# Encoder step with expert gathers: four groups of token tiles in place of three

## Chip, core and metric

The kernel runs on one core of a Trainium2 chip. The time is the device time of one execution in microseconds, from runs of the same inputs; lower is better.

## The reference

One layer of a streaming encoder for 1024 prompt tokens and 8 running streams of 16 tokens each, which together fill nine tiles of 128 tokens (0 to 7 prompt, 8 the sample tile). All in float32.

```python
h = rms_norm(x, norm1_g)
rq, rk, rv, rg, fq, fk, fv, logf = project(h, w_in, ...)   # 1024 -> 7 x 512 + 8 columns
ro, s_new = retention(rq, rk, rv, s0)                      # chunkwise recurrent, 8 heads of 64
fo = fox_prompt(fq, fk, fv, logf)                          # causal softmax attention, decay in the logits
   # sample tile: fox_sample over 256 cached frames + 16 new ones of each stream
x = x + combine(ro, rg, fo, ret_out_g, fox_out_g, w_out)   # per-head norms, gate, 1024 x 1024
x = x + peer(rms_norm(x, norm2_g), peer_wq, peer_keys, peer_u, peer_v)

def peer_tokens(x, wq, keys, u, v):
    q = (x @ wq)                                           # 1024 -> 2048
    s1, s2 = q . keys[0], q . keys[1]                      # 128 keys each, 8 heads
    e = the 16 best pairs of each head                     # 128 experts per token of 16384
    w = softmax(scores) * gelu(x . u[e])
    return sum(w * v[e])
```

Each token reads the rows of u and v of its 128 experts, 8 KB per expert.

## The kernel before

The last part of the kernel (`phase_tail`) is meant here; earlier parts project and attend for the first tiles and do the retention of some. In `phase_tail` the expert rows are gathered: for each of nine tiles 128 indirect DMAs on GpSimd (`gather`, line 1912), each bringing one expert of each of 128 tokens, 1 MB, into a ring of `NR = 9` buffers. The list of expert numbers must have been moved into place by ScalarE (`move_blocks`, line 1964, after `rexp`). VectorE forms the dot product of each gathered row with x (line 2836), ScalarE the tanh of gelu (line 2129), TensorE adds the weighted v rows into `yp` (line 2466) and gives four ring buffers back. So the engines work through 1152 gathers in the order of the tiles.

Between these, every engine does the front work of later tiles, in groups. `GROUPS = 3`, `GT = 3`: tiles 0 to 2, 3 to 5 and 6 to 8. A front consists of steps, each a tuple such as `("pmm", 0, j, half)`:
- `project` (`pload`, `phts`, `pmm`, `pact`, `psum`, `ppow`, `pnrm`, `pturn`): queries, keys and values of attention for the six tiles 3 to 8 (`LATE = TILES - GT`), all in the front of group 1. 18 units `pmm` (line 2292): three column blocks of c_win by six tiles. Results go to DRAM (`qts`, `kts`, `new_fox_k`, `new_fox_v`).
- `retain` (`lload`, `lhts`, `lmm` line 2234, `lrot` line 2680, `lval` line 2008, `lout` line 2263, `lup`, `lret`): retention of tiles 3, 4, 5 in group 1 and 6, 7 in group 2 (`RETAINED`). `lval` of group 1 waits for `rexp` and `rgate` of tile 2, since the memory is shared with the choice of experts. Group 2 loads the transposed tiles 6 and 7 once more in `lhts`.
- sample attention (`sload`, `sprep`, `skeys` line 2331, `sscore`, `snorm`, `sback` line 2374): in group 2, for tile 8, over the caches.
- `load`, `loadk`, `decay`, `foxs`, `foxp`, `foxq`, `foxv`, `fout`: attention of the group's prompt tiles, head by head.
- `hload`, `wload`, then `hsq` to `hxt`: output projection with w_out (eight chunks of 512 KB), residual, second norm; x1 is stored.
- routing: `rq` (line 2414, c_wq in four blocks `qload`, `hadd`, `rload`), `rturn`, `rscore` (keys in four blocks), `rtop`; four blocks for each tile, so twelve for a group of three.
- the choice (a second thread): `rcand`, `rexp`, `rgate`, `rmove` of each tile. `rexp` and `rmove` bring the list and the gates into place (line 1964 for both).

`front_steps` lists the steps with estimated costs and what each needs. `deal` plays them against the stream of gathers and fixes for every engine ahead of which gather (or fourth one) a step stands: `due[engine][n]`. The program of each engine is in that order. SyncE issues all loads and stores of the fronts in such an order; the 16 DMA engines serve these and GpSimd's gathers.

The order of groups is also the order of lists: tile 3's first gather needs group 1's whole front up to the choice of tile 3, tile 6's that of group 2.

Of the kernel before, what the change touches and what calls it, by code (L numbers as in the profile page):

```python
# [16 lines left out]
P = 128  # L17
D = 1024
# [14 lines left out]
def emit(nc, a):  # L33

    ctx = ExitStack()
    with ctx:
# [889 lines left out]
        GROUPS = 3  # L926
        GT = TILES // GROUPS
# [3 lines left out]
        def tiles_of(g):  # L931

            return [t for t in range(GT * g, GT * g + GT) if t < PT]

        FOX = [(g, h, t) for g in range(GROUPS) for h in range(NH) for t in tiles_of(g)]
        FIRST = [FOX.index((g, 0, GT * g)) for g in range(GROUPS)] + [len(FOX)]
# [4 lines left out]
        LATE = TILES - GT  # L941
        NKEPT = {g: sum(len(RETAINED[x]) for x in RETAINED if x < g) for g in RETAINED}
        PJ = 3 * LATE

# [4 lines left out]
        def front_steps():  # L949
# [14 lines left out]
            def project(start):  # L964

                add(rest, ("pload", 0, 0), sp=(bulk((2.1, 16), (1.6, 4)), ("pe", ("rq", 0, 9, 1)), ("dve", ("rcand", 0, 0, CANDH - 1))))
                add(rest, ("pload", 0, 1), sp=(bulk((2.1, 16), (0.5, 2)), ("pe", ("rq", 0, 11, 1))))
                add(rest, ("phts", 0, 1), sp=(bulk((1.6, 4)), *start))
                for j in range(PJ + 3):
                    if j < PJ:  # L970
                        q = j // LATE
                        used = ("dve", ("pnrm", 0, j)) if q < 2 else ("act", ("pact", 0, j))
                        part = [("sp", ("phts", 0, 1))] if j == GT else []
                        add(rest, ("pmm", 0, j, 0), pe=(3.8, ("sp", ("pload", 0, q)), *part, *bank("AB"[j % 2], *used)))
                        add(rest, ("pmm", 0, j, 1), pe=(3.8,))
                    if j == LATE:
                        add(rest, ("pload", 0, 2), sp=(bulk((2.1, 16)), ("pe", ("pmm", 0, LATE - 1, 1))))
                    if j == 2 * LATE:
                        add(rest, ("lload", 1, 0), sp=(bulk((2.1, 16)), ("pe", ("pmm", 0, 2 * LATE - 1, 1))))
                    if 1 <= j <= PJ:  # L980
                        m = j - 1
                        old = [("dve", ("psum", 0, m - 2))] if 2 <= m < 2 * LATE else []
                        old += [("pe", ("pturn", 0, min(m - 2, 2 * LATE - 1)))] if m >= 2 * LATE else []
                        old += [("sp", ("pnrm" if m - 2 < 2 * LATE else "pact", 0, m - 2))] if m >= 2 * LATE else []
                        add(rest, ("pact", 0, m), sp=(bulk((0.26 if m >= 2 * LATE else 0.0, 2)), ("act", ("pact", 0, m))), act=(0.7, ("pe", ("pmm", 0, m, 1)), *old))
                        if m < 2 * LATE:
                            old = [("pool", ("ppow", 0, m - 2))] if m >= 2 else []
                            add(rest, ("psum", 0, m), dve=(0.7, ("act", ("pact", 0, m)), *old))
                            old = [("dve", ("pnrm", 0, m - 2))] if m >= 2 else []
                            add(rest, ("ppow", 0, m), pool=(2.5, ("dve", ("psum", 0, m)), *old))  # L990
                            old = [("pe", ("pturn", 0, m - 2))] if m >= 2 else []
                            old += [("sp", ("pnrm", 0, m - 2))] if m >= LATE + 2 else []
                            old += [("sp", ("pload", 0, 1))] if m == 0 else []
                            add(rest, ("pnrm", 0, m), dve=(1.3, ("pool", ("ppow", 0, m)), *old), sp=(bulk((0.26 if m >= LATE else 0.0, 2)), ("dve", ("pnrm", 0, m))))
                    if 2 <= j <= 2 * LATE + 1:
                        m = j - 2
                        old = [("sp", ("pturn", 0, m - 2))] if m >= 2 else []
                        add(rest, ("pturn", 0, m), pe=(0.75, ("dve", ("pnrm", 0, m)), *bank("CD"[m % 2], "act", ("pturn", 0, m))),
                            act=(0.7, ("pe", ("pturn", 0, m)), *old), sp=(bulk((0.26, 0.5)), ("act", ("pturn", 0, m))))

            def retain(g, routed):

                NL = len(RETAINED[g])
                n, NJ = 4 * GT, 4 * NL
                chosen = [("act", ("rexp", 0, GT - 1)), ("dve", ("rgate", 0, GT - 1))] if g == 1 else []
                if g == 1:
                    before = [None, ("pe", ("pmm", 0, PJ - 1, 1))]
                    clear = [("dve", ("pnrm", 0, 2 * LATE - 1))]
                else:
                    before = [("pe", ("rq", g - 1, 2 * GT - 1, 1)), ("pe", ("rq", g - 1, 3 * GT - 1, 1))]  # L1010
                    clear = [("pe", ("rq", g - 1, n - 1, 1))]
                if g == 2:
                    add(rest, ("lload", g, 0), sp=(bulk((2.1, 16)), before[0]))
                add(rest, ("lload", g, 1), sp=(bulk((2.1, 16)), before[1]))
                add(rest, ("lhts", g), sp=(bulk((0.52 * NL if g == 2 else 0.0, 4), (0.1, 0.25), (0.26, 2)), *clear))
                for j in range(NJ + 1):
                    if j < NJ:
                        q = j // NL
                        used = ("dve", ("lrot", g, j)) if q < 2 else ("act", ("lval", g, j)) if q == 2 else ("dve", ("lgate", g, j))
                        add(rest, ("lmm", g, j, 0), pe=(3.8, ("sp", ("lload", g, q)), *([("sp", ("lhts", g))] if g == 2 else []), *bank("AB"[j % 2], *used)))  # L1020
# [6 lines left out]
                    if 0 <= m < 2 * NL:  # L1027
                        late = [] if m else routed if g == 1 else [("pe", ("rscore", g - 1, n - 1))]
# [13 lines left out]
                    if 0 <= i < NL:  # L1042
                        add(rest, ("lsc", g, i), pe=(1.4, ("act", ("lturn", g, NL + i)), *bank("CD", "dve", ("lsc", g, i))),
                            dve=(1.5, ("pe", ("lsc", g, i))))
                if g == 1:
                    add(rest, ("loadk", g), sp=(bulk((0.26 * 2 * GT, 4)), ("pe", ("lmm", g, NJ - 1, 1))))
                    add(rest, ("loadv", g), sp=(bulk((0.26 * 4, 2)), ("dve", ("lmul", g, NJ - 1))))
# [13 lines left out]
            def fox(g, n):  # L1061
                _, h, t = FOX[n]
                if t == GT * g and h >= 1:
# [5 lines left out]
                wait = [("sp", ("load", g)), ("sp", ("loadk", g)), ("dve", ("rgate", g - 1, GT - 1))] if g and n == FIRST[g] else []  # L1069
# [33 lines left out]
            for g in range(GROUPS):  # L1103
                lo, hi, nt = FIRST[g], FIRST[g + 1], len(tiles_of(g))
                routed = [("pe", ("rscore", g - 1, 4 * GT - 1))] if g else []
                if g == 1:
                    project(routed + [("dve", ("rtop", 0, 4 * GT - 1, 4))])
                    routed = [("sp", ("pact", 0, PJ - 1)), ("sp", ("pturn", 0, 2 * LATE - 1)), ("sp", ("pnrm", 0, 2 * LATE - 1))]
# [4 lines left out]
                if nt < GT:  # L1113
# [33 lines left out]
                full = ("dve", ("fout", g, PAIRS - 1))  # L1147
                add(rest, ("hload", g), sp=(bulk((3.7, 4)) if g else bulk((1.6, 4)), full))
                for i in range(GT):
# [9 lines left out]
                def out_step(step):  # L1159
# [3 lines left out]
                    elif kind == "t":  # L1163
# [3 lines left out]
                        if g and i == GT - 1:  # L1167
                            add(rest, ("qload", g), sp=(bulk((2.1, 16), (0.26, 2)), ("pe", ("hturn", g, i))))
                    elif kind == "m":
# [3 lines left out]
                        weight = ("sp", ("hload", g) if half or g == 0 else ("wload", g, PAIRS - 1))  # L1173
                        add(rest, ("hmm", g, i, q),
                            pe=(3.8, ("act", ("hturn", g, i)), weight, *held))
                    elif kind == "a":
                        turned = [("pe", ("hxt", g, 1))] if g and i == GT - 1 else []
                        add(rest, ("hadd", g, i), dve=(1.5, ("pe", ("hmm", g, i, 3))), act=(1.2, ("dve", ("hadd", g, i))),
                            sp=(bulk((4.2 if g and i == GT - 1 else 0.0, 16), (0.8 if i == (GT - 1 if g else 0) else 0.52, 4)), ("dve", ("hadd", g, i)), ("pe", ("hmm", g, i, 3)), *turned))
# [11 lines left out]
                n = 4 * GT  # L1191
# [14 lines left out]
                def score_keys(i):  # L1206
                    old = [("dve", ("rtop", g, i - 2, 4))] if i >= 2 else []
                    b = block_of(g, i)[0]
                    keys = ("sp", ("hadd", g, GT - 1 if g else 0) if g == 0 or b == 1 else (("qload", g), None, ("rload", g, 1), ("rkeys", g))[b])
# [4 lines left out]
                for i in range(n + 1):  # L1214
                    if i < n:
                        b = block_of(g, i)[0]
                        if g and i == GT + 1:
                            add(rest, ("rload", g, 1), sp=(bulk((2.1, 16), (0.26, 2)), ("pe", ("rscore", g, GT - 1))))
                        if g and i == 2 * GT + 1:
                            add(rest, ("rkeys", g), sp=(bulk((0.26, 2)), ("pe", ("rscore", g, 2 * GT - 1))))  # L1220
                        data = ("sp", ("hload", g) if g == 0 else (("qload", g), ("hadd", g, GT - 1), ("hadd", g, GT - 1), ("rload", g, 1))[b])
# [1770 lines left out]
```

## Time and profile before

| | us |
|---|---|
| median of 3 runs | 3685.2 |
| lowest, highest | 3684.13, 3697.69 |
| the profiled execution | 3679.3 |
| span of the profile | 3677.5 |
| PE busy | 2333.5 (63%) |
| DVE busy | 2423.8 (66%) |
| POOL busy | 1396.9 (38%) |
| ACT busy | 494.2 (13%) |
| indirect gathers' queue | 1208.03 MB, 79.8% of 16 engines' span |
| queue of the other DMAs | 147.32 MB, 10.7% |

PE is TensorE, DVE VectorE, ACT ScalarE, POOL GpSimd, SP SyncE. Times are microseconds unless marked ns. The profile is one execution; DMA shares are the mean busy share of 16 DMA engines (a little over 1 comes from how packets are timed). A waiting time is put down to what came last, and can name a stand-in: TensorE at line 2466 gives a ring buffer back after VectorE and the gather before it.

### The profile page before, as it was taken

The page shows a single profiled execution, that of the slowest core. Times are in us where ns is not written, and L with a number is a line of the kernel's source. Part 1 is how long each engine was busy: PE and PEld are TensorE (multiplying, and loading weights), DVE is VectorE, ACT ScalarE, POOL GpSimd, SP SyncE. Part 2 cuts the span into 40 slices and gives each one's busy share as a digit, 9 for nine tenths or more (in the row PEclk, how much of TensorE's full clock was granted, in tenths as well). Part 3 has the DMA queues.
Part 4 walks back from the last instruction along what each step waited for, and adds up shares of the span by engine and source line. Part 5 has one row for each costly group of instructions (what it writes and reads, how often), then busy time and mean ns, then how long its engine had stood idle before and what let it go on. Part 6 is the DMA issues. An engine that isn't in the chain of part 4 may idle for free.

```text
span 3677.5 us, 32189 instructions
## 1 busy us (share of the span) xinstructions
PE 2333.5 (63%) x10543; PEld 921.9 (25%) x10543; DVE 2423.8 (66%) x6345; ACT 494.2 (13%) x1368; POOL 1396.9 (38%) x1276
## 2 busy tenths in 40 slices
PE   7997887878767678766366676877343343334333
PEld 3544433322333233222133243332000000000000
DVE  3232578986666658889855566588988565565555
ACT  1113211111022211111021121111111000000000
POOL 0010035533434433424333344434444444444443
PEclk9999999989778889986666688998566576556565
DMA  3145289999999999989999999999999999999999
GB/s 145 41 143 199 102 355 405 362 419 402 390 393 405 418 406 412 413 329 402 398 414 399 395 415 420 411 411 409 416 405 418 420 416 421 412 422 420 418 417 372
DMA packets 227334, 1357.99 MB, mean 369 GB/s; under 512 B 34320, under 2 KB 53656, under 8 KB 76000
## 3 DMA queue, kind: packets, MB, share of 16 engines
q0 software_dynamic: 165888, 1208.03, 79.8%
q1 hardware_dynamic: 60992, 147.32, 10.7%
q8 instruction: 84, 1.38, 0.1%
q10 hardware_dynamic: 288, 0.59, 0.1%
q14 instruction: 82, 0.67, 0.0%
HBM read 1331.00 MB, written 24.85 MB: 369 GB/s over the span
## 4 chain that ended last, share of the span: by engine, by line
DMA 38%; PE 23%; DVE 15%; POOL 9%; issue 6%; ACT 1%; DVEq 0%; POOLq 0%; ACTq 0%
DMA M<-in_peer_uv,M 38%; PE yp L2466 12%; POOL M L1912 8%; DVE M L2836 6%; PE ab L2414 2%; PE ab L2234 1%; PE ab L2177 1%; DVE exg L2853 1%; DVE strips L2858 1%; PE d L2212 1%; PE ef L2448 1%; DVE gel L2845 1%; PE d L2393 1%; DVE gel L2847 1%; PE c L2200 1%
## 5 line engine op out<-in xcount | busy, mean ns | idle before, releaser
L1912 POOL DMA_INDIRECT M<-in_peer_uv,M x1152 | 1294.3, 1124 | 1820.8 <-PE yp L2466 1463.6
L2836 DVE SCALAR_TENSOR_TENSOR M<-M 128x1024 f32<-128x1024 f32 x1152 | 1408.0, 1225 | 791.5 <-DMA M<-in_peer_uv,M 757.5
L2466 PE MATMUL yp<-M,strips 128*32 128x512 f32 x4608 | 854.8, 880 | 1090.8 <-DVE strips L2858 1041.2
L2466 PEld LDWEIGHTS yp<-M,strips 128*32 128x32 f32 x4608 | 154.3, 141 | 1663.4 <-DVE strips L2858 1268.7
L2129 ACT ACTIVATE gel<-gel 128x4 f32<-128x4 f32 x288 | 59.2, 205 | 1995.8 <-DVE gel L2847 1977.8
L2414 PE MATMUL ab<-M 128*128 128x512 f32 x576 | 264.0, 607 | 4.1 <-ACT M L2083 4.1
L2234 PE MATMUL ab<-M 128*128 128x512 f32 x320 | 152.3, 627 | 18.6 <-DVEq L2684 18.6
L2414 PEld LDWEIGHTS ab<-M 128*128 128x128 f32 x576 | 107.3, 194 | 149.9 <-issue 145.4
L2292 PE MATMUL ab<-M 128*128 128x512 f32 x288 | 132.9, 613 | 9.9 <-DVEq L2632 9.9
L434 PE MATMUL z<-M 128*128 128x512 f32 x272 | 120.6, 600 | 0.9 <-PEq L105 0.9
L2651 DVE CUSTOM_DVE_ANT_0 M<-ab,M 128x896 f32<-128x896 f32 (+6 forms) x64 | 48.3, 755 | 83.5 <-PE ab L2178 67.1
L2858 DVE SCALAR_TENSOR_TENSOR strips<-gel,exg 128x128 f32<-128x128 f32 x288 | 84.0, 292 | 24.6 <-ACT gel L2129 13.4
L2200 PE MATMUL c<-ident,M 128*128 128x128 f32 x288 | 55.5, 307 | 65.0 <-ACT M L1950 46.9
L2836 DVE DVE_READ_ACCUMULATOR M<-M 128x1 f32 x1152 | 94.6, 82 | 0.0
L2853 DVE TENSOR_TENSOR exg<-e,gel 128x128 f32<-128x128 f32 x288 | 84.0, 292 | 10.0
L2234 PEld LDWEIGHTS ab<-M 128*128 128x128 f32 x320 | 62.0, 201 | 109.3 <-issue 103.7
L2212 PE MATMUL d<-M 128*64 128x128 f32 x576 | 86.7, 302 | 0.4 <-ACT M L1958 0.4
L2177 PE MATMUL ab<-M 64*128 64x512 f32 (+3 forms) x192 | 85.5, 555 | 2.4 <-DVE mins L2651 2.4
L2448 PE MATMUL ef<-M,ident 128*32 128x512 f32 x576 | 76.0, 657 | 13.9 <-ACT M L2125 13.7
L2292 PEld LDWEIGHTS ab<-M 128*128 128x128 f32 x288 | 54.5, 196 | 87.4 <-issue 87.3
L2212 PEld LDWEIGHTS d<-M 128*64 128x64 f32 x576 | 70.2, 151 | 18.4 <-issue 14.7
L1937 ACT ACTIVATE M<-M,mins 128x896 f32<-128x896 f32 (+6 forms) x64 | 49.6, 775 | 136.2 <-DVE mins L2651 129.9
(305 smaller groups left out, 2506.7 us busy)
## 6 DMA issues: line engine op xcount, KB each, us to landing
M<-in_c_win SPq DMA_DIRECT2D x17, 2048.0 KB, 11.1
M<-in_c_wq SPq DMA_DIRECT2D x12, 2048.0 KB, 11.8
M<-in_peer_uv,M POOLq DMA_INDIRECT x1152
M<-in_w_out SPq DMA_DIRECT2D x24, 512.0 KB, 9.9
M<-in_x_prompt SPq DMA_DIRECT2D x16, 512.0 KB, 11.2
x_scratch<-M SPq DMA_DIRECT2D x9, 512.0 KB
M<-x_scratch SPq DMA_DIRECT2D x9, 512.0 KB
M<-hts_scratch SPq DMA_DIRECT2D x8, 512.0 KB, 10.2
```

The costliest lines, as they stand in the source:

```text
L434: last = nc.tensor.matmul(z[n % 3][:, :], hT[:, k, t * P:(t + 1) * P], wbuf[:, slot(gi), k, :], start=(k == 0), stop=(k == KC - 1))
L1912: nc.gpsimd.indirect_dma_start(ring[n % NR], None, a["peer_uv"], bass.IndirectOffsetOnAxis(ap=idxH[:, t % 6, s // 4, s % 4:s % 4 + 1], axis=0)
L2177: nc.tensor.matmul(s[:, c:c + w], rows_q[b0:b0 + 64, r], rows_k[b0:b0 + 64, r, c:c + w], start=True, stop=c + w < width)
L2212: last = nc.tensor.matmul(Dk[b0:b0 + 64, 0:P], (vg if g else vn)[:, j, h * HD:(h + 1) * HD], pT[:, n % 2, j, :], start=(j == 0), stop=(j = ...
L2234: last = nc.tensor.matmul(half_ab[j % 2], l_h[i][:, k, :], pw[q % 2][:, k, :], start=(k == 0), stop=(k == KC - 1))
L2292: last = nc.tensor.matmul(half_ab[j % 2], hTl[i][:, k, :], f_pw(q)[:, k, :], start=(k == 0), stop=(k == KC - 1))
L2414: last = nc.tensor.matmul(half_ab[i % 2], xT[:, tt, k, :], wq(g, b)[:, k, :], start=(k == 0), stop=(k == KC - 1))
L2448: last = nc.tensor.matmul(EF[32 * b:32 * b + 32, half, :], ident[:, 32 * j:32 * j + 32], xb[:, 512 * half:512 * half + 512], start=True, s ...
L2466: last = nc.tensor.matmul(yp[32 * j:32 * j + 32, 512 * c:512 * c + 512], strips[:, n % 2, j, :], ring[(4 * n + j) % NR][:, D + 512 * c:D + ...
L2836: nc.vector.scalar_tensor_tensor(out=row, in0=row, scalar=1.0, in1=xrep[:, s % 4, :], op0=ALU.mult, op1=ALU.mult, accum_out=dots[:, t % 2, ...
L2853: link(nc.vector.tensor_tensor(exg[:, :, :], bc(e32[:, :].unsqueeze(1), [P, 4, 32]), bc(g[:, 3, :].unsqueeze(2), [P, 4, 32]), ALU.mult))
L2858: nc.vector.scalar_tensor_tensor(out=strips[:, n % 2], in0=bc(g[:, 2, :].unsqueeze(2), [P, 4, 32]), scalar=1.0, in1=exg[:, :, :], op0=ALU. ...
```

## The change

Four groups in place of three: tiles 0 to 2, 3 to 5, 6 and 7, and the sample tile 8 alone. `GT` stays 3 as the size of the first; offsets use `G0[g]`, sizes `NG[g]`, and the group of a tile `OF[t]`.

Attention projection is split by group (`PROJECTED`): tiles 3 to 5 in group 1's front, 6 to 8 at the beginning of group 2's. So `LATE` is 3, a pass has nine units instead of 18, and c_win's three blocks and the two gains are loaded in each pass. The transposed tiles of a pass (`l_h`) serve the retention after it too, so group 2's `lhts` loads none. The step `phts` is gone. Counters of projection run on from the first pass to the second; VectorE's first `lrot` of either group waits until the stores of its projection have landed, and the first two `pnrm` of the second pass for the last stores of values of the first.

Sample attention is in group 3 (`SG`), with the output projection and the routing of tile 8. Group 3 has no prompt tiles, so no `load` and no `wload`: `hload` brings all eight chunks of w_out. It loads the four blocks of c_wq and the four of keys like every group. `loadk` of group 2 needs only retention's last projection unit now, and `load` its last `lout`. SyncE's `hadd` of a group's last tile waits for `hs_done` of the same tile instead of `xt_mm`. The output steps of groups of one and two tiles have orders of their own. `keys2`, `l_o` and `l_sq` of group 2 lie elsewhere in memory.

The core of the diff (index changes alone are left out):

```diff
-        GROUPS = 3
-        GT = TILES // GROUPS
+        GROUP = [[0, 1, 2], [3, 4, 5], [6, 7], [8]]
+        GROUPS, GT = len(GROUP), len(GROUP[0])
+        G0, NG = [x[0] for x in GROUP] + [TILES], [len(x) for x in GROUP]
+        OF = {t: g for g in range(GROUPS) for t in GROUP[g]}
+        SG = OF[ST]
...
-        LATE = TILES - GT
+        PROJECTED = {1: [3, 4, 5], 2: [6, 7, 8]}
+        LATE = GT
...
-            def project(start):
-
-                add(rest, ("pload", 0, 0), sp=(bulk((2.1, 16), (1.6, 4)), ("pe", ("rq", 0, 9, 1)), ("dve", ("rcand", 0, 0, CANDH - 1))))
-                add(rest, ("pload", 0, 1), sp=(bulk((2.1, 16), (0.5, 2)), ("pe", ("rq", 0, 11, 1))))
-                add(rest, ("phts", 0, 1), sp=(bulk((1.6, 4)), *start))
+            def project(g):
+
+                if g == 1:
+                    add(rest, ("pload", g, 0), sp=(bulk((2.1, 16), (1.6, 4)), ("pe", ("rq", 0, 9, 1)), ("dve", ("rcand", 0, 0, CANDH - 1))))
+                    add(rest, ("pload", g, 1), sp=(bulk((2.1, 16), (0.5, 2)), ("pe", ("rq", 0, 11, 1))))
+                else:
+                    n = 4 * NG[g - 1]
+                    add(rest, ("pload", g, 0), sp=(bulk((2.1, 16)), ("pe", ("rq", g - 1, n - NG[g - 1] - 1, 1))))
+                    add(rest, ("pload", g, 1), sp=(bulk((1.6, 4), (2.1, 16), (0.5, 2)), ("pe", ("rscore", g - 1, n - 1))))
                 for j in range(PJ + 3):
                     if j < PJ:
                         q = j // LATE
...
+                        add(rest, ("pmm", g, j, 0), pe=(3.8, ("sp", ("pload", g, max(q, g - 1))), *bank("AB"[j % 2], *used)))
+                        add(rest, ("pmm", g, j, 1), pe=(3.8,))
...
-                if g == 2:
-                    add(rest, ("lload", g, 0), sp=(bulk((2.1, 16)), before[0]))
-                add(rest, ("lload", g, 1), sp=(bulk((2.1, 16)), before[1]))
-                add(rest, ("lhts", g), sp=(bulk((0.52 * NL if g == 2 else 0.0, 4), (0.1, 0.25), (0.26, 2)), *clear))
+                add(rest, ("lload", g, 1), sp=(bulk((2.1, 16)), ("pe", ("pmm", g, PJ - 1, 1))))
...
+                add(rest, ("loadk", g), sp=(bulk((0.26 * (tiles_of(g)[-1] + 1), 4)), ("pe", ("lmm", g, NJ - 1, 1))))
...
-                    project(routed + [("dve", ("rtop", 0, 4 * GT - 1, 4))])
-                    routed = [("sp", ("pact", 0, PJ - 1)), ("sp", ("pturn", 0, 2 * LATE - 1)), ("sp", ("pnrm", 0, 2 * LATE - 1))]
+                routed = [("pe", ("rscore", g - 1, 4 * NG[g - 1] - 1))] if g else []
+                if g in PROJECTED:
+                    project(g)
+                    routed = [("sp", ("pact", g, PJ - 1)), ("sp", ("pturn", g, 2 * LATE - 1)), ("sp", ("pnrm", g, 2 * LATE - 1))]
...
-                if nt < GT:
+                if g == SG:
...
-                    routed = [("act", ("sback", g))]
-                if g == 2:
-                    add(rest, ("loadk", g), sp=(bulk((0.26 * (GT * g + nt), 4)), *routed))
-                add(rest, ("load", g), sp=(bulk((0.4, 2)) if g == 0 else bulk((0.8, 1.5), (0.26 * 2, 2)) if g == 1 else bulk((1.6, 2), (0.26 * (GT * g + nt), 2)),
-                                           *([("pe", ("lout", g, last))] if g == 1 else routed)))
-                if g:
-                    spread_decay(g, 0, *(routed if g == 1 else ()))
+                if g == 0:
+                    add(rest, ("load", g), sp=(bulk((0.4, 2)),))
+                elif nt:
+                    add(rest, ("load", g), sp=(bulk((0.8, 1.5), (0.26 * (2 if g == 1 else 8), 2)), ("pe", ("lout", g, last))))
+                    spread_decay(g, 0, *routed)
                     spread_decay(g, 1)
...
+                full = ("dve", ("fout", g, PAIRS - 1)) if nt else ("act", ("sback", g))
+                add(rest, ("hload", g), sp=(bulk((0.52 * NG[g] + (0 if g == 0 else 2.1 if nt else 4.2), 4)), full))
+                for i in range(NG[g]):
                     old = [("dve", ("hsum", g, i - 1))] if i else []
                     add(rest, ("hsq", g, i), act=(0.8, full, *old))
...
-                    "n0 t0 n1 m00 t1 n2 m01 m02 m03 a0 m10 t2 x0 m11 m12 b0 m13 a1 m20 x1 m21 b1 m22 m23 a2 x2", "")
+                    (None, "n0 t0 m00 m01 m02 m03 a0 x0 b0", "n0 t0 n1 m00 m01 t1 m02 m03 a0 m10 x0 m11 m12 b0 m13 a1 x1",
+                     "n0 t0 n1 m00 t1 n2 m01 m02 m03 a0 m10 t2 x0 m11 m12 b0 m13 a1 m20 x1 m21 b1 m22 m23 a2 x2")[NG[g]], "")
...
+                        if q == 1 and g > 1:
+                            sp.wait_ge(s_mm, 4 * G0[g])
+                            load_hT(g)
...
-                            for i, t in enumerate(late):
-                                sp.dma_start(l_h[i].rearrange("p k n -> p (k n)"), a["hts"][t]).then_inc(lh_in, 16)
...
+                        sp.wait_ge(s_mm, 4 * G0[g])
+                        sp.wait_ge(lst_out, 32)
+                        sp.dma_start(mix[:, 0, 0:GW], a["rets"][ST]).then_inc(mix_in, 16)
...
-                        sp.wait_ge(ofin, 4 * g + 4)
+                        sp.wait_ge(ofin, 4 * min(g + 1, SG))
                         if g == 1:
                             sp.wait_ge(lbd_out, 16)
+                        if g == SG:
+                            sp.wait_ge(fT_ev, 1)
                         if g:
-                            load_wout(g, range(4, KC))
-                        for i in range(GT):
-                            t = GT * g + i
+                            load_wout(g, range(0 if g == SG else 4, KC))
+                        for t in GROUP[g]:
...
-                        if m == 0 and g == 1:
+                        if m == 0:
                             for b in range(2):
-                                dve.wait_ge(pt_out[b], 16 * LATE)
-                                dve.wait_ge(pk_out[b], 8 * LATE)
-                                dve.wait_ge(pv_out[b], 8 * LATE)
+                                dve.wait_ge(pt_out[b], 16 * g * LATE)
+                                dve.wait_ge(pk_out[b], 16 * g * KOUT[b])
+                                dve.wait_ge(pv_out[b], 16 * g * VOUT[b])
```

## Rows read from the trace of the kernel before

**Rows 1.** Page, part 2: DMA busy tenths and GB/s in 40 slices
```profile
DMA  3145289999999999989999999999999999999999
GB/s 145 41 143 199 102 355 405 362 419 402 390 393 405 418 406 412 413 329 402 398 414 399 395 415 420 411 411 409 416 405 418 420 416 421 412 422 420 418 417 372
```
**Rows 2.** Source view, line 1912: ns min/median/max, first and last start; idle us, times
```profile
L1912 POOL DMA_INDIRECT M<-in_peer_uv,M x1152: 932/948/2017, 440.7 to 3658.4; - x192
...
  PE yp L2466: 1463.6, 265
...
  ACT M L1964: 46.3, 7
```
**Rows 3.** Windows: length, PE, PEld, DVE, ACT, POOL busy, PEclk, DMA share, GB/s
```profile
3013.29:3336.86 323.57, 121.02 (x592) 21.30 (x592) 191.72 (x419) 11.16 (x40) 141.73 (x129) 0.62 1.01 418
480.00:3658.00 3178.00, 1906.46 (x8887) 714.82 (x8885) 2248.52 (x5884) 388.69 (x1112) 1346.72 (x1204) 0.75 0.99 407
```
**Rows 4.** DMA queues, 3013.29 to 3336.86: packets, MB, share of 16 engines
```profile
q0 software_dynamic: 18402, 134.00, 100.1%
```
**Rows 5.** DMA queues, 1360 to 1590
```profile
q1 hardware_dynamic: 2277, 14.20, 14.9%
```
**Rows 6.** Windows of three stretches with idle DMA engines, columns as in rows 3
```profile
645.00:660.00 15.00, 14.19 (x48) 5.91 (x47) 12.38 (x24) 4.79 (x20) 7.13 (x7) 1.00 0.32 128
...
1595.00:1615.00 20.00, 6.03 (x40) 1.12 (x32) 17.51 (x42) 6.17 (x21) 2.04 (x3) 0.76 0.08 24
...
2080.00:2085.00 5.00, 2.89 (x17) 1.11 (x9) 2.42 (x5) 1.28 (x3) 3.18 (x4) 1.00 0.51 154
```
**Rows 7.** Timeline of POOL between tiles 2 and 3: start, us, idle before
```profile
1582.66 1.31 POOL L1912 DMA_INDIRECT M<-in_peer_uv,M  x1 [0.30 <-issue]
1612.35 0.94 POOL L1912 DMA_INDIRECT M<-in_peer_uv,M  x1 [28.38 <-ACT M L1964]
```
**Rows 8.** DMA issues, whole span: count, KB each, median us to landing
```profile
M<-in_c_win SPq DMA_DIRECT2D x17, 2048.0 KB, 11.1
M<-in_c_wq SPq DMA_DIRECT2D x12, 2048.0 KB, 11.8
...
M<-in_w_out SPq DMA_DIRECT2D x24, 512.0 KB, 9.9
...
M<-hts_scratch SPq DMA_DIRECT2D x8, 512.0 KB, 10.2
...
M<-in_keys_t SPq DMA_DIRECT2D x12, 256.0 KB, 11.9
...
kts_scratch<-M SPq DMA_DIRECT2D x9, 256.0 KB, 16.5
...
M<-qts_scratch SPq DMA_DIRECT2D x2, 768.0 KB, 25.7
...
M<-in_fox_qn_g SPq DMA_DIRECT2D x2, 256.0 KB, 8.9
```
**Rows 9.** Source view, line 2292 (projection units), columns as in rows 2
```profile
L2292 PE MATMUL ab<-M x288: 592/592/1192, 560.9 to 789.1; 128*128 128x512 f32 x144
```
**Rows 10.** Timeline of ACT: gates of tile 2 moved, retention's first value copy
```profile
831.32 4.31 ACT L1964 COPY M<-gate 32x32 f32<-32x32 f32 x16
...
897.31 0.59 ACT L2008 COPY M<-ab 128x512 f32<-128x512 f32 x1
```
**Rows 11.** Source view: lines 2263 and 2374, and line 2414 from 2300 to 2600
```profile
L2263 PE MATMUL ab<-M x80: 275/421/476, 962.3 to 1709.4; 128*128 128x64 f32 x80
L2374 PE MATMUL ab<-ident,M x4: 421/421/474, 1996.4 to 1997.1; 128*128 128x128 f32 x4
L2414 PE MATMUL ab<-M x192: 592/592/1223, 2376.0 to 2547.9; 128*128 128x512 f32 x192
```
**Rows 12.** Source view of line 1964, 2500 to 2900, and POOL's timeline at tile 6
```profile
L1964 ACT CAST M<-M x48: 231/244/250, 2637.3 to 2850.0; 32x32 int32<-32x32 f32 x48
2686.41 0.95 POOL L1912 DMA_INDIRECT M<-in_peer_uv,M  x1 [0.30 <-issue]
```

More of the change, by code:

```diff
@@ L931, in tiles_of @@
         def tiles_of(g):
-            return [t for t in range(GT * g, GT * g + GT) if t < PT]
+            return [t for t in GROUP[g] if t < PT]
         FOX = [(g, h, t) for g in range(GROUPS) for h in range(NH) for t in tiles_of(g)]
-        FIRST = [FOX.index((g, 0, GT * g)) for g in range(GROUPS)] + [len(FOX)]
+        FIRST = [sum(x[0] < g for x in FOX) for g in range(GROUPS + 1)]
         WIDE = [sum(t >= 4 for _, _, t in FOX[:n]) for n in range(len(FOX) + 1)]
@@ L940, in emit @@
         PAIRED = 84
-        LATE = TILES - GT
+        PROJECTED = {1: [3, 4, 5], 2: [6, 7, 8]}
+        LATE = GT
         NKEPT = {g: sum(len(RETAINED[x]) for x in RETAINED if x < g) for g in RETAINED}
         PJ = 3 * LATE
+        KOUT, VOUT = ([sum((o + f) % 2 == b for f in range(LATE)) for b in range(2)] for o in (LATE, 0))
         def bulk(*parts):
@@ L971, in project @@
                         q = j // LATE
[L972 to L975, printed above, removed]
+                        used = ("dve", ("pnrm", g, j)) if q < 2 else ("act", ("pact", g, j))
+                        add(rest, ("pmm", g, j, 0), pe=(3.8, ("sp", ("pload", g, max(q, g - 1))), *bank("AB"[j % 2], *used)))
@@ L988, in project @@
[L988 to L993, printed above, removed]
@@ L1068, in fox @@
                         add(rest, ("decay", g, h + 1), sp=(bulk((0.2, 2)), ("dve", ("foxs", g, last))))
-                wait = [("sp", ("load", g)), ("sp", ("loadk", g)), ("dve", ("rgate", g - 1, GT - 1))] if g and n == FIRST[g] else []
+                wait = [("sp", ("load", g)), ("sp", ("loadk", g)), ("dve", ("rgate", g - 1, NG[g - 1] - 1))] if g and n == FIRST[g] else []
                 old = [("act", ("foxs", g, n - 2))] if n - 2 >= FIRST[g] else []
@@ L1249, in front_steps @@
                             out_step(step)
-                for i in range(GT):
+                for i in range(NG[g]):
                     if g == 0 and i == 0:
@@ L1535, in phase_tail @@
             oh0 = M[:, 35840:36864].rearrange("p (k j) -> p k j", j=TOPK)
-            keys2 = [four(M[:, 38400:38912]), four(S[:, 6144:6656])]
+            keys2 = [four(M[:, 38400:38912]), four(spare[:, GW + D:])]
             keys4 = [M[:, o:o + 1024].rearrange("p (s i n) -> p s i n", s=2, i=4) for o in (37888, 34304)]
@@ L1622, in load_keys, with load_hT @@
                         sp.dma_start(keysT(g, b), a["keys_t"][:, 4 * b:4 * b + 4, :]).then_inc(key_in[b], 16)
-                def load_hT(part):
-                    for i in range(GT * part, GT * part + GT):
-                        sp.dma_start(hTl[i].rearrange("p k n -> p (k n)"), a["hts"][GT + i]).then_inc(ph_in[part], 16)
+                def load_hT(g):
+                    for i, t in enumerate(PROJECTED[g]):
+                        sp.dma_start(l_h[i].rearrange("p k n -> p (k n)"), a["hts"][t]).then_inc(ph_in, 16)
                 def load_wout(g, chunks=range(KC)):
```

351 lines of the change are left out of this document (160 added, 191 removed).

## The prediction

> **What bounds the kernel now.** I read the page first, the row of DMA tenths and of GB/s [rows 1]. From the sixth of the 40 slices on it stands at 9 almost throughout, with 390 to 420 GB/s, and one slice falls to 329 GB/s with a 7. So from about 480 us to the end the sixteen DMA engines are busy. What they carry are the expert gathers: 1152 instructions of line 1912, from 440.7 to 3658.4 us [rows 2]. GpSimd, which issues them, is itself mostly idle: it waits 1463.6 us for TensorE to give ring buffers back, and 46.3 us for a list of experts (line 1964) [rows 2].
>
> A wait for a ring buffer could mean a slow consumer, so the windows come next. The first row of [rows 3] is the stretch in which tile 7 is gathered, 3013.29 to 3336.86. No front work is left there: VectorE is busy 192 of 323.57 us and TensorE 121, at a granted clock of 0.62, while the DMA share is 1.01 at 418 GB/s. The buffers come back late because they fill late. TensorE's clock is in no term of what follows. The second row, of the whole stretch from 480 to 3658 says the same: DMA share 0.99. The chain on the page (38% gathers, 23% TensorE) follows one path through a ring and is no argument against that.
>
> So the time is a sum: the bytes moved after about 480 us, times the DMA time of a byte, plus the stretches in which the DMA engines stand still. Price of a megabyte: in the tile-7 stretch the gathers' queue moved 134.00 MB in 100.1% of 323.57 us, 2.42 us per MB [rows 4]. Between 1360 and 1590, where weight loads of SyncE run beside gathers, the loads' queue moved 14.20 MB in 14.9% of 230 us, 34.3 us, again 2.41 us per MB [rows 5]. A load costs the stream what a gather of its size costs.
>
> Where the engines stand still: of the five largest stretches three stand in [rows 6]. Idle share times length gives 0.68 x 15 = 10.2 us (645 to 660), 0.37 x 10 = 3.7 (825 to 835), 0.92 x 20 = 18.4 (1595 to 1615), 2.6 (1950) and 2.5 (2080), 37.4 us together. The third is the one that the change can reach: the last gather of tile 2 is issued at 1582.66, the first of tile 3 at 1612.35, after 28.38 us of waiting for the list of tile 3 to be moved (line 1964) [rows 7].
>
> **The change, part by part.**
>
> 1. Bytes, counted from the issue sizes [rows 8]. Added by a fourth group, which needs all of its weights once more: four loads of c_wq (12 for three groups now) 8192 KB, eight of w_out (24 now) 4096 KB, four of the keys (12 now) 1024 KB. Added by the second projection pass: three loads of c_win 6144 KB and its two gains 512 KB. Gone: before, six transposed tiles were loaded for the projection and two of them again for retention (8 issues); now three and three serve both, 1024 KB less. The queries of the third group no longer bring the sample tile, 256 KB less. Sum 18688 KB = 19.14 MB. Loads of x, caches, keys and values, and all stores, are the same in number.
> 2. Their price. All of it falls after 1500 us, where the share is 1.00 or more outside the named stretches: 13.6 MB of it even later than 2300, in the stretches of tiles 6 and 7, which are now pure gathering. 19.14 x 2.42 = 46.3 us, on the path in full. From the other side: at the mean of the whole stretch, 407 GB/s [rows 3], it is 47.0 us; nothing, if it all fell into idle time, which the idle sum of 37.4 us doesn't allow even in principle. I take 46.3. The Trainium skill ("DMA: Bandwidth & Descriptors", Specifications) gives an HBM limit of about 358 GB/s for a core; by it the same bytes would be 53.5 us (an estimate). The trace doesn't agree: 418 GB/s [rows 3].
> 3. What group 1's front loses. Its projection was 18 units (six tiles, three column blocks), each two halves of eight instructions, x288 in all, from 560.9 to 789.1 [rows 9] and a last one of some 4 us: 232 / 18 = 12.9 us a unit. Nine go to the next front: up to 116 us earlier. But the value copies of retention wait for the list and gates of tile 2, whose second move starts at 831.32, while the first value copy is at 897.31 [rows 10]. So the front can gain no more than 66 us, less the VectorE work that now runs ahead of that list; I take 55. From there to the list of tile 3 nothing is changed. The list, ready at 1612 now, then comes at about 1556, and it is wanted at some 1584: 28 us to spare. The stretch of 18.4 us closes. Bounds: 0 (if the shift were under some 10 us, which no row suggests) and 18.4.
> 4. What group 2's front gets. It gains nine projection units, 9 x 12.9 = 116 us, and loses the whole sample attention, from retention's last output product at 1709.4 to its turn back at 1996.4, 287 us [rows 11], and a third of output projection and routing: twelve routing blocks between 2376.0 and 2548, 14.3 us each, four fewer, 57 us [rows 11]. Its list for tile 6 is moved from 2637.3 now, 49 us ahead of the first gather of tile 6 at 2686.41 [rows 12]. Afterwards: 2637 - 55 + 116 - 287 - 57 = about 2355. Cover of 330 us; costed at nothing.
> 5. The new front of tile 8: 287 us of sample attention, an output projection of one tile, four routing blocks at 14.3 and a list, together some 500 us from about 2330, so ready by about 2850. Tile 8's first gather is at 3336.86 now. The work moves into a stretch in which VectorE is busy 59% and TensorE 37% [rows 3]. Costed at nothing but its bytes. If that cover were gone, every microsecond of lateness would cost one.
> 6. Added waits. On VectorE, retention's first rotation in group 2 now waits until the projected queries, keys and values have landed in DRAM; queued behind it on VectorE are the dot products of line 2836, and behind these TensorE and the ring. Group 1 has the same wait now, at line 2680. The keys' stores land after 16.5 us in the median [rows 8]; the ring of nine buffers holds 9 x 2.53 = 23 us of gathers (323.57 / 128 = 2.53). So 0 to 16.5, and I take 0, since the ring is the longer of the two. The waits of ScalarE and SyncE on the same counters stand behind the same stores. On SyncE the fourth group's loads are queued ahead of the x rows of the next tile; these are loaded a tile ahead. On GpSimd the small power operations of projection move between gathers of a later tile, which have idle time of the ring before them.
> 7. Small dips of 2.5 us, as at 2080 [rows 6], come with the phases of each front. A front more gives a few, less what group 2 loses: 0 to 6, I take 2.
>
> Sum, against the profiled execution: 3679.3 + 46.3 - 18.4 + 2 = 3709. That execution lies 5.9 below the median of the runs, 3685.2, so the median to expect is 3715; I write 3714, about 0.8% slower.
>
> **Rivals.**
>
> *The loads are hidden (the other side).* Mechanism: a load that nobody waits for takes only idle DMA time. Then only the closed stretch is left: 3685.2 - 18.4 = 3667, faster by 0.5%. It decides as soon as the DMA share in the stretch of tiles 6 to 8 leaves room: 13.6 MB would need 33 us of room there. For it: the new front has over 400 us of slack. Against: a share of 1.01 there [rows 3], and the loads beside gathers at full price [rows 5]. The Trainium skill ("Trainium Kernel Development and Optimization", Best Practices) advises to overlap DMA with compute; taken as a promise that overlapped loads are free it would give this time, and rows 5 speak against it. Chance 4%.
>
> *More idle time closes.* With half the projection gone from the stretch in which VectorE is busiest (tile 1 and 2's lists), the stalls at 645 and 825 could close too: 13.9 us more, 3700, within 0.5%. Against: at 12.9 us a unit from 560.9 on, only the first seven of the units have run before 655, and nine stay in this front, so that stretch sees the same work. It needs the order dealt out for tile 0's second half to be changed. Chance 12%.
>
> *The stretch at 1595 doesn't close*, because the front of group 1 is held by something other than projection (VectorE is busy 17.5 of 20 us there [rows 6]), or group 2's loads and steps, now due earlier, press on tile 3's list: 3714 + 18 = 3732. It decides if the list of tile 3 isn't at least 28 us earlier. Chance 11%.
>
> *A wait takes its place:* the landing wait of step 6, at its full 16.5 us: 3730. Chance 5%.
>
> **How the numbers follow.** The forecast itself, 3714 within about 10, has 68%. The range goes from 3694 (the second rival, with its own scatter) to 3735 (third and fourth). A measurement of this kernel tells about 0.5% from no change, 18 us: below 3667 counts as faster, above 3704 as slower. Faster: the first rival, 4%. Same: the second, 12%, and the low edge of the forecast, 7%. Slower: the rest, 77%.
>
> **What would show it.** Right: DMA issues of c_wq x16, w_out x32, c_win x20; megabytes of the hardware queue up by 19; no GpSimd wait for line 1964 at tile 3; in the stretches of tiles 6 and 7 a share of 1.01 still, but longer by 13.6 x 2.42 = 33 us together. Group 1's value copy at about 840. Wrong: a share well under 1 at tiles 3, 6 or 8, a first gather of tile 6 or 8 that waits for its list, VectorE idle before retention's first rotation, or a tile 6 or 7 that takes the loads without becoming longer.

## Result, and the profile after

| | before | after |
|---|---|---|
| median | 3685.2 | 3710.7 |
| lowest to highest | 3677.6 to 3697.7 (7 runs) | 3699.6 to 3724.9 (7 runs) |
| profiled execution | 3679.3 | 3713.85 |
| ratio, 95% interval | | 1.0067 (1.0048 to 1.0085) |

Slower by 25.5 us in the medians, 0.7%; the forecast was 3714. The page of the changed kernel, parts 2 and 3: the slice with 329 GB/s [rows 1] is gone (its digit in the row of tenths is an 8; the prediction calls it a 7), the gathers' queue carries what it did, and the queue of the other DMAs 166.46 MB where it had 147.32.

```profile
DMA  3145289999999999999999999999999999999998
GB/s 144 41 142 197 103 350 401 391 393 402 387 401 405 414 408 413 404 408 415 414 401 418 412 412 380 404 419 396 415 406 421 421 417 419 417 420 418 420 417 372
...
q0 software_dynamic: 165888, 1208.03, 79.1%
q1 hardware_dynamic: 63728, 166.46, 11.8%
```

The difference is 19.14 MB, the figure of the forecast. Its DMA issues, against [rows 8]:

```profile
M<-in_c_win SPq DMA_DIRECT2D x20, 2048.0 KB, 11.8
M<-in_c_wq SPq DMA_DIRECT2D x16, 2048.0 KB, 13.7
...
M<-in_w_out SPq DMA_DIRECT2D x32, 512.0 KB, 11.6
...
M<-in_keys_t SPq DMA_DIRECT2D x16, 256.0 KB, 8.2
```

Where the time went is best read from the first gather of each third tile. The starts of gathers 0, 384 and 768 and of the last one cut each kernel into three stretches; they are the windows below, first of the kernel before, then of the changed one (length, busy times of PE, PEld, DVE, ACT, POOL, granted clock, DMA share, GB/s).

```profile
440.73:1612.35 1171.62, 883.59 (x3896) 370.26 (x3894) 866.71 (x2454) 193.21 (x520) 479.19 (x432) 0.87 0.96 393
1612.35:2686.41 1074.06, 692.29 (x3412) 296.49 (x3412) 782.67 (x2116) 161.88 (x451) 446.11 (x401) 0.74 1.00 408
2686.41:3658.42 972.01, 367.04 (x1760) 63.81 (x1760) 622.85 (x1420) 49.17 (x186) 432.40 (x383) 0.61 1.01 417
```

```profile
444.90:1580.40 1135.50, 815.70 (x3648) 336.46 (x3646) 851.72 (x2447) 188.77 (x524) 486.49 (x418) 0.84 0.97 397
1580.40:2723.80 1143.40, 771.94 (x3660) 332.25 (x3660) 822.19 (x2203) 174.74 (x479) 473.98 (x415) 0.79 1.00 408
2723.80:3691.70 967.90, 368.63 (x1760) 64.42 (x1760) 597.17 (x1338) 41.14 (x153) 431.25 (x384) 0.61 1.01 419
```

Tiles 0 to 2 are 36.1 us shorter: the stall at tile 3 is gone, and with it 6.1 MB of loads that now come later. Tiles 3 to 5 are 69.3 us longer. The loads' queue carried this in their stretch, before and after:

```profile
q1 hardware_dynamic: 10896, 37.17, 8.9%
...
q1 hardware_dynamic: 18384, 62.43, 13.8%
```

That is 25.3 MB more, 61 us at 2.42 us a megabyte. The gathers' queue moved another 2.9 MB more in this stretch, since in the kernel before no gather was under way when this stretch began. Tiles 6 to 8 carry the same bytes and are 4.1 us shorter. Together 29.1 us more from first to last gather. Of the 5.4 us by which the profiled span grew further, 4.2 lie before the first gather (444.9 against 440.7), where nothing was changed, and the rest behind the last.

The gathers at tile 3, and the ScalarE operations that bring the lists of tiles 2, 3, 6 and 8 into place (timelines of the changed kernel: start, us, idle before):

```profile
1579.12 0.97 POOL L1890 DMA_INDIRECT M<-in_peer_uv,M  x1 [0.30 <-issue]
1580.39 0.94 POOL L1890 DMA_INDIRECT M<-in_peer_uv,M  x1 [0.30 <-issue]
```

```profile
837.91 4.27 ACT L1942 CAST M<-M 32x32 int32<-32x32 f32 x16
843.98 0.57 ACT L1986 COPY M<-ab 128x512 f32<-128x512 f32 x1
...
1557.13 4.26 ACT L1942 CAST M<-M 32x32 int32<-32x32 f32 x16
...
2375.77 4.29 ACT L1942 CAST M<-M 32x32 int32<-32x32 f32 x16
...
2798.68 4.30 ACT L1942 CAST M<-M 32x32 int32<-32x32 f32 x16
```

Gather 384 at 1580.39 was issued 0.30 us after its forerunner ended, like most others, where it had waited 28.38 [rows 7]. Its list is moved from 1557.13, 23 us ahead. The list of tile 6 is 348 us ahead of gather 768 at 2723.8; tile 8's, at 2798.68, some 570 us ahead of gather 1024 at 3371.05.

### The profile page after: what moved, and what is told of

Same layout as the page of the kernel before. It is cut to its first block, busy times and chain, and to the rows that moved or that the text cites. A ratio compares the mean times of both kernels' runs of the same rounds, so it can differ in the third digit from the quotient of the medians.

```text
span 3712.0 us, 32206 instructions
## 1 busy us (share of the span) xinstructions
PE 2350.8 (63%) x10543; PEld 926.4 (25%) x10543; DVE 2422.7 (65%) x6345; ACT 494.6 (13%) x1368; POOL 1430.9 (39%) x1276
## 3 DMA queue, kind: packets, MB, share of 16 engines
q1 hardware_dynamic: 63728, 166.46, 11.8%
## 4 chain that ended last, share of the span: by engine, by line
DMA 36%; PE 24%; DVE 16%; POOL 9%; issue 6%; ACT 2%; POOLq 0%; DVEq 0%; ACTq 0%
DMA M<-in_peer_uv,M 36%; PE yp L2442 12%; POOL M L1890 8%; DVE M L2816 7%; PE ab L2390 3%; PE d L2190 1%; PE ab L2155 1%; PE ab L2210 1%; DVE exg L2833 1%; DVE strips L2838 1%; PE ef L2424 1%; PE d L2369 1%; PE c L2369 1%; DVE gel L2825 1%; DVE M L2497 1%
## 5 line engine op out<-in xcount | busy, mean ns | idle before, releaser
L1890 POOL DMA_INDIRECT M<-in_peer_uv,M x1152 | 1327.5, 1152 | 1810.2 <-PE yp L2442 1469.9
L2442 PE MATMUL yp<-M,strips 128*32 128x512 f32 x4608 | 872.9, 897 | 1116.5 <-DVE strips L2838 1065.1
```

What stands on the lines that cost most here:

```text
L1890: nc.gpsimd.indirect_dma_start(ring[n % NR], None, a["peer_uv"], bass.IndirectOffsetOnAxis(ap=idxH[:, t % 6, s // 4, s % 4:s % 4 + 1], axis=0)
L2442: last = nc.tensor.matmul(yp[32 * j:32 * j + 32, 512 * c:512 * c + 512], strips[:, n % 2, j, :], ring[(4 * n + j) % NR][:, D + 512 * c:D + ...
```

## Experiments

The theory: from the first gather on, the time is the bytes of all DMAs, at about 2.42 us a megabyte, plus the stretches in which the DMA engines stand still for want of a list. The rivals: loads that nobody waits for are hidden; the price lies in the engine work of a fourth front; the stall at tile 3 has nothing to do with projection. Besides the median, each run is read by its time from first to last gather in the profile, since the part before the first gather differs from run to run (last section). That is 3217.7 us before and 3246.8 after. It comes from one profiled execution of each kernel, and how much it scatters by itself was not measured; the medians are the check on it.

**Fewer bytes in the fourth group** (on the changed kernel; seven eighths of the fourth group's c_wq and w_out are left out, so tile 8's results are not the reference's):

```diff
                 def load_wq(g, b):
-                    sp.dma_start(wq(g, b), a["c_wq"][:, b]).then_inc(wq_in[b], 16)
+                    few = 1 if g == SG else KC
+                    sp.dma_start(wq(g, b)[:, 0:few, :], a["c_wq"][:, b].rearrange("p (k c) -> p k c", k=KC)[:, 0:few, :]
+                                 if len(a["c_wq"][:, b].shape) == 2 else a["c_wq"][:, b, 0:few]).then_inc(wq_in[b], 16)
...
-                        sp.dma_start(wout(g, k), a["w_out"][0, k * P:(k + 1) * P, :]).then_inc(w_in[k], 16)
+                        w = P if g == SG else D
+                        sp.dma_start(wout(g, k)[:, 0:w], a["w_out"][0, k * P:(k + 1) * P, 0:w]).then_inc(w_in[k], 16)
```

> The changed kernel with the fourth group's reload cut in bytes and in nothing else: each of its four c_wq loads brings one of eight row blocks, each of its eight w_out loads 128 of 1024 columns (tile 8's results are therefore not the reference's). Same count of DMAs, same steps, waits and matmuls. Bytes less: 7/8 of 4 x 2.097 MB and 7/8 of 8 x 0.524 MB = 11.0 MB. Theory (every byte costs the gather stream its own DMA time, 2.42 us per MB): 26.6 us less than the changed kernel, 3684, about the time of before. Rival (reloads are hidden, the slowdown comes from the steps of a fourth front): 3711, unchanged. In the trace the theory wants tile 5's stretch, 385.8 us, some 27 us shorter and the stretches of tiles 6 and 7 as they are (324, 323).

Measured: 3690.6, ratio to the kernel before 1.0007 (0.9992 to 1.0022); the changed kernel has 1.0067. From first to last gather 3219.3, 27.5 less than the changed kernel. Queue and window of tile 5's stretch, the changed kernel first, then this one:

```profile
q1 hardware_dynamic: 4604, 22.00, 13.9%
...
2338.00:2723.80 385.80, 241.63 (x1180) 104.63 (x1180) 274.05 (x755) 53.10 (x172) 151.00 (x132) 0.70 0.99 407
```

```profile
q1 hardware_dynamic: 4619, 11.05, 7.9%
...
2345.70:2705.60 359.90, 232.99 (x1180) 100.68 (x1180) 274.40 (x755) 53.11 (x172) 148.31 (x133) 0.73 0.99 406
```

25.9 us for 10.95 MB, 2.37 us per MB, with the same 1180 matmul instructions and the same VectorE time. The other stretches stayed within 2 us each. Over the whole of first to last gather it is 27.5 us for 11.01 MB, 2.50 us per MB. Against the kernel before, this one moves 8.13 MB more (155.45 MB in the loads' queue), 19.7 us at 2.42, and lacks the stall of 18.4: 1.3 us more by the theory, 1.6 measured. So the bytes carry the price of the fourth front, and its steps next to nothing. The hidden-load rival is out.

**More bytes, on the kernel before:**

```diff
                     if t + 1 < TILES:
                         load_x1(t + 1)
+                    for i in {6: range(5), 7: range(5, 9)}.get(t, ()):
+                        sp.wait_ge(q_mm, 4 * TILES)
+                        sp.wait_ge(s_mm, 4 * TILES)
+                        sp.wait_ge(lg_in, 32 + 16 * i)
+                        sp.dma_start(wq(2, 3), a["c_wq"][:, 3]).then_inc(lg_in, 16)
```

> The kernel before, with nine loads of one c_wq block (2.097 MB each, 18.9 MB) put on SyncE behind the x loads of tiles 7 and 8, one after the other, into memory that no step reads any more. Nobody waits for them but the next of them. No engine work is added. Theory: 18.9 x 2.42 = 45.7 us more, 3685 + 46 = 3731, and the stretches of tiles 6 to 8 longer by that in sum, at an unchanged DMA share of 1.01. Rival (a load for which nobody waits takes idle DMA time): 3685, unchanged.

Measured: 3727.6, ratio 1.0114 (1.0087 to 1.014), which is 42 us. From first to last gather 3260.8, 43.1 more. Tiles 6 and 7 of this kernel took 693.0 us instead of 650.45 (first the window here, then that of the kernel before), with the same instructions on every engine to within one or two; GpSimd is busy 10 us longer over as many gathers:

```profile
2690.60:3383.60 693.00, 248.68 (x1184) 43.49 (x1184) 432.30 (x1003) 38.04 (x146) 296.01 (x256) 0.59 1.01 418
```

```profile
2686.41:3336.86 650.45, 244.81 (x1184) 42.91 (x1184) 433.58 (x1004) 38.12 (x146) 286.13 (x257) 0.62 1.01 416
```

43.1 us for 18.87 MB is 2.28 us per MB, a little under the 2.42 used. In this kernel a load that nobody waits for costs nearly its full time, at a DMA share of 1.01.

**The list first, on the kernel before:** an order of steps alone, to price the stall without moving bytes.

```diff
-                        if start + cost <= bound + slack[e]:
+                        urgent = e == "dve" and th == 1 and by_need(e)[0] == 1
+                        if start + cost <= bound + slack[e] * (3 if urgent else 1):
```

> The kernel before, with one number in the order of steps changed: the choice of experts of the first tile of a group may run on VectorE up to three times the usual slack ahead of the dot products that are due. No bytes and no work change. It tests what the stall at tile 3 costs by itself: the list of tile 3 comes earlier only as far as dot products are put off. Theory: the stall (18.4 us of idle DMA) shrinks by 5 to 14, time 3671 to 3680; if all of it closes, 3667. Rival (the stall costs nothing, since work is only put off to later): 3685. Second rival (dot products put off give ring buffers back late, and the stall moves into tile 2): 3685 or more, with the DMA share below 1 before 1595.

Measured: 3675.8, ratio 0.9973 (0.9957 to 0.9989); 3204.1 from first to last gather, 13.6 less. Tile 2's stretch is 397.6 us where it was 409.1. GpSimd's timeline at tile 3:

```profile
1613.36 1.02 POOL L1913 DMA_INDIRECT M<-in_peer_uv,M  x1 [8.97 <-ACT M L1965]
```

It waits 8.97 us instead of 28.38. That is 19.4 us less, for 13.6 us less from first to last gather. A wait of GpSimd is not the same as idle DMA engines, since gathers issued before are still under way. Two windows of this kernel at that wait:

```profile
1610.00:1615.00 5.00, 2.51 (x12) 0.59 (x16) 4.86 (x13) 3.01 (x13) 1.02 (x1) 0.50 0.64 265
1615.00:1620.00 5.00, 4.12 (x36) 0.78 (x32) 3.40 (x11) 3.47 (x9) 2.58 (x2) 0.85 0.78 241
```

Idle share times length is 1.8 + 1.1 = 2.9 us, where the kernel before had 18.4 [rows 6]: 15.5 us of idle time closed. The stall costs about its idle DMA time, and it can be shortened with no bytes at all.

**Split projection, three groups:** one part of the change alone, the sample tile back in group 2.

```diff
-        GROUP = [[0, 1, 2], [3, 4, 5], [6, 7], [8]]
+        GROUP = [[0, 1, 2], [3, 4, 5], [6, 7, 8]]
...
+                    routed = [("act", ("sback", g))]
+                    add(rest, ("loadk", g), sp=(bulk((0.26 * (G0[g] + nt), 4)), *routed))
...
-                            load_wout(g, range(0 if g == SG else 4, KC))
+                            load_wout(g, range(4, KC))
...
-                        nc.scalar.copy(mix[:, 0, GW:], half_ab[0]).then_inc(fT_ev, 1)
+                        nc.scalar.copy(mix[:, ST - G0[SG], GW:], half_ab[0]).then_inc(fT_ev, 1)
```

> One part of the change alone: three groups as before, with the sample tile in group 2, but projection of tiles 6 to 8 in group 2's front. Bytes against before: c_win 6144 KB, gains 512 KB, transposed tiles 1024 KB less: 5.77 MB, 14.0 us. Stall at tile 3 closed: 18.4 less. Group 2's list for tile 6, at 2637 before: 55 earlier from the shift and 116 later from nine units, so 2698, against a first gather of tile 6 wanted at about 2682: 16 us late, costing 0 to 16. Theory: 3685 + 14.0 - 18.4 = 3681, up to 3697 if the list is late; the first gather of tile 3 by 1585. Rival (the stall at tile 3 isn't due to projection): first gather of tile 3 at 1610, time 3699 or more.

Measured: 3676.7, ratio 0.9974 (0.9959 to 0.999), faster than both kernels. From first to last gather 3213.3, 4.4 less than before. The theory's own sum was 14.0 - 18.4, also 4.4 less, but with some luck: the loads' queue carried 5.50 MB more (152.82 against 147.32), not 5.77, which makes 13.3 - 18.4. The runs put it at 9.6 less with an interval from 4 to 15, so the profile's figure lies within. Timelines of GpSimd at tile 3 and at tile 6, and the queue of the other DMAs over the span:

```profile
1578.33 1.41 POOL L1904 DMA_INDIRECT M<-in_peer_uv,M  x1 [0.30 <-issue]
...
2687.14 0.95 POOL L1904 DMA_INDIRECT M<-in_peer_uv,M  x1 [6.02 <-ACT M L1956]
```

```profile
q1 hardware_dynamic: 61424, 152.82, 11.1%
```

At tile 3 there is no wait, with three groups too: projection held that list, and taking nine units out freed it. At tile 6 the list is 6.0 us late, not 16. The step from here to the changed kernel is the fourth group alone: 166.46 - 152.82 = 13.64 MB and 3246.8 - 3213.3 = 33.5 us, 2.46 us per MB (the ratios, 1.0067 and 0.9974, say 34 us). It buys those 6 us of waiting, and even they are hardly idle DMA time. The window with the end of that wait, in the kernel of this experiment:

```profile
2685.00:2690.00 5.00, 1.32 (x8) 0.00 (x0) 4.76 (x19) 4.03 (x17) 2.56 (x2) 0.84 0.91 329
```

A share of 0.91 in 5 us is 0.45 us idle, and the windows of 5 us on either side have 0.97.

**Both orders together.** The edit of the third experiment on the kernel of the fourth:

> Three groups with the split projection (as e4_three_split) together with the order of e3_list_first: the choice of a group's first tile up to three times the slack ahead of the due dot products. In e4_three_split the list of tile 6 was 6.0 us late and nothing was left to close at tile 3. Theory (the time is bytes plus idle stretches): 3 to 6 us less than e4_three_split from first to last gather (3213), so 3208, and against the kernel before a ratio of 0.9965 to 0.998. Rival (gains of the two add, 10 + 8 us, since each has its own cause): first to last gather 3200, ratio 0.995.

Measured: 3684.8, ratio 0.9994 (0.9979 to 1.0008), and 3230.4 from first to last gather, 17 more than without it. Both expectations missed; of the ratio only the theory's upper end, 0.998, touches the interval. The size of the step is uncertain: the profiled execution was the slowest of twelve (3698.2), and the two ratios, 0.9994 and 0.9974, differ by only 7 us, with intervals that overlap. Timeline of GpSimd at tile 6:

```profile
2711.14 0.95 POOL L1905 DMA_INDIRECT M<-in_peer_uv,M  x1 [15.62 <-ACT M L1957]
```

The first gather of tile 6 came 24 us later than in the fourth experiment (2687.14), and so did its list, though its choice had more right of way. The setting can change the order of every later step, and group 2's list came later. Which step is late was not traced. The loads' queue carried the same 152.82 MB over the span. Tiles 4 and 5, the fourth experiment first, then this one:

```profile
1961.26:2687.14 725.88, 499.94 (x2520) 221.24 (x2520) 504.19 (x1361) 112.29 (x267) 294.06 (x269) 0.82 1.00 411
...
1963.88:2711.14 747.26, 529.67 (x2610) 233.81 (x2610) 510.56 (x1387) 116.46 (x278) 301.00 (x269) 0.79 0.98 401
```

21.4 us longer, of which an idle share of 0.02 in 747 us is about 15 us, an estimate from rounded shares. So this profile doesn't contradict the theory that time is bytes plus idle DMA stretches; what missed is the forecast of which stretches close.

**Tile 0's second half first too:**

```diff
-                    if g and t == 0:
+                    if t == 0:
```

> As e5_split_list_first, and the same preference also for tile 0 of the first group, whose second half list is late now (10 us of idle DMA around 650). Work and bytes unchanged. Theory: if the list moves forward by its whole wait, 10 us less than e5_split_list_first; since VectorE is busy 84% of this stretch, part of it is given back at tile 1 (VectorE work of the same amount has to be done before its list): 3 to 10 less, first to last gather 3198 to 3205. Rival (VectorE is the limit there, so the order doesn't matter): same as e5_split_list_first.

Measured: 3701.3, ratio 1.0047 (1.0029 to 1.0065); 3248.4 from first to last gather. The stall before the second half of tile 0 did go, but tile 0's stretch grew from 398.1 to 407.0 us and tile 2's from 379.6 to 390.7 (both against the fifth experiment), and GpSimd waited 19.16 us for tile 6's list. Neither theory gave that. Tile 0's DMA share is 0.91 where it was 0.94: the idle time there grew, at its beginning (a share of 0.31 or less in each 5 us from 480 to 500). Against the fourth experiment, by the shares of the nine tiles, the idle time is some 36 us more, an estimate from rounded shares, and the time 35.1. So the prices of bytes and of idle DMA time hold here too; what an order of steps does to the stalls was forecast wrongly twice by adding up parts.

## Why the prediction was right, and where it missed

*Bound by DMA* (what bounds the kernel): held, and is shown by the first two experiments. They took bytes away and added bytes with no engine work, and from first to last gather the time moved by 2.50 and 2.28 us per MB.

*Steps 1 and 2, bytes and price*: 19.14 MB to the digit. 46.3 us was the price forecast. It was not measured as a whole. The fourth group's 13.64 MB were: 33.5 us. The second pass's 5.50 MB were only seen together with the closed stall; at 2.42 they are 13.3, an estimate, 46.8 together. At the 2.28 to 2.50 of the two byte experiments the whole would be 44 to 48. The Trainium skill's limit of about 358 GB/s for a core ("DMA: Bandwidth & Descriptors", Specifications) would have made it 53.5, an estimate. The traces here don't agree with it: tiles 6 to 8 of the changed kernel were gathered at 419 GB/s.

*Where the bytes fall: this step missed.* It said that 13.6 MB come in the stretches of tiles 6 and 7 and make these 33 us longer. They are 324.0 and 323.2 us, where they were 326.9 and 323.6. All reloads of the fourth group were issued within tile 5's stretch, from 2568.66 us on; it is 385.8 us where it was 349.0. The sum didn't notice, since a byte costs about the same in any saturated stretch; that was luck as far as the place goes, and it would have shown had tile 5 had idle DMA time. The working had the material: it put the end of the fourth front at about 2850, and the loads come well ahead of that end. "All of it falls after 1500" was wrong in the same way: tiles 0 to 2 lost 6.1 MB, which the second front asks for later.

*Step 3*: the shift was put at 55 us, held by the value copies of retention. They start at 843.98 instead of 897.31, 53 earlier, and do stand right behind the list of tile 2 (837.91). Tile 3's list was forecast to be ready at about 1556; its moving ran from 1557.13 to 1561.4, 19 us ahead of its gather and not 28. The stall closed. That projection had held it is shown by the fourth experiment, with three groups; that the value copies set the size of the shift is read from the two timelines only.

*Steps 4 and 5*: tile 6's list forecast for 2355, measured 2375.8; tile 8's forecast for about 2850, measured 2798.7. Both within covers of hundreds of microseconds. That the cover was so large was itself the sign, not used in the forecast, that a fourth group was more than tile 6 needed: with three groups the list is only 6.0 us late. The forecast for this in the fourth experiment, 16 us, was too high. Tile 6's list was 21 us later than forecast, and which term of that sum was off was not followed up.

*Steps 6 and 7*: VectorE's first rotation of the second pass (line 2659) began where the read-out of a dot product ended, without a wait; 0 was right (timeline of the changed kernel).

```profile
1737.25 0.08 DVE L2816 DVE_READ_ACCUMULATOR M<-M 128x1 f32 x1
1737.25 0.69 DVE L2659 TENSOR_TENSOR M<-ab,M 128x512 f32<-128x512 f32 x1
```

The allowance of 2 us for dips can't be told from the rest: 46.3 - 18.4 + 2 = 29.9 against 29.1 measured between first and last gather. One new dip is the 380 GB/s in the 25th slice above; part of it, in the changed kernel:

```profile
2230.00:2235.00 5.00, 4.33 (x26) 1.41 (x24) 4.87 (x14) 1.18 (x2) 0.94 (x1) 1.00 0.38 154
```

## What to carry to other kernels

Once the DMA engines are saturated, price a change by its bytes and by the idle DMA time that it closes, and check whether its added loads have any idle time to hide in; here the change bought about 18 us for about 46. Price a stall by the idle time of the DMA engines and not by how long the issuing engine waits: 28.38 us of waiting were 18.4 us of idle time, 8.97 were 2.9, 6.02 were under 1. When a change has two parts, one that closes a stall and one that protects against the next, price them apart: the first alone was worth having (ratio 0.9974), the second cost 33.5 us against a wait of 6. A cheaper remedy may do as well: the order of steps alone, with no byte added, gave 0.9973. A list or buffer that is ready 300 us early can be a sign that bytes could be saved there.

## What was not expected of the hardware

The part before the first gather does the same work in the kernel before and in the first experiment, and it scatters. TensorE is busy 289 and 291 of 320 us in it, and the clock granted from 120 to 440 us differs. Two profiles of it, the first of the kernel before, the second of the first experiment:

```profile
120.00:440.00 320.00, 288.64 (x1164) 142.45 (x1163) 102.94 (x275) 67.22 (x170) 29.28 (x37) 0.96 0.36 118
```

```profile
120.00:440.00 320.00, 291.07 (x1141) 145.15 (x1140) 91.53 (x254) 64.45 (x161) 29.35 (x37) 0.93 0.35 117
```

The first gather starts at 440.7 and 454.2 us in them, and at 455.2 with a clock of 0.92 in the third experiment. That is up to 14 us between single executions, as much as most of the effects measured here; the later start goes with the lower clock, and no run changed the clock alone. The time from first to last gather leaves this part out, though it may have a scatter of its own. After 440 us the granted clock is 0.58 to 0.92 by tile. In tiles 6 to 8 it isn't the limit, as TensorE is busy only about 123 of 323 us a tile at 0.61; for the tiles before, of which 0 to 2 have TensorE busy for 68 to 81% of their stretches, this isn't shown.
